# Output weights in another order of loading: the second half before the seventh sequence's keys, the first half behind its values

**Profiler page.** One profiled execution on the slowest core, in us unless ns is written; L12 is line 12 of the kernel. 1 busy time (PEld: TensorE's weight loads), 2 busy tenths in 40 slices (PEclk: granted clock), 3 DMA queues, 4 the chain that ended last, 5 costly groups with the idle time before them and its releaser, 6 DMA issues.

```text
span 706.6 us, 11064 instructions
## 1 busy us (share of the span) xinstructions
PE 631.2 (89%) x4217; PEld 373.1 (53%) x4217; DVE 360.5 (51%) x704; ACT 216.6 (31%) x458; POOL 195.1 (28%) x220
## 2 busy tenths in 40 slices
PE   4679999999999999899999989999989967768985
PEld 1256666664766566534444447767645435434442
DVE  2051557485656656554200542345727498873922
ACT  2325413524251353110010324554143233421011
POOL 0005045212804340420000118999801011210000
PEclk9789999999999999999999999999999999998999
DMA  8994533893687389748997463344699999999980
GB/s 289 365 383 176 192 122 120 302 322 120 229 315 267 114 300 332 278 175 284 334 389 283 141 228 120 120 172 158 233 401 402 387 374 410 407 401 408 383 353 7
DMA packets 82192, 190.66 MB, mean 270 GB/s; under 512 B 4151, under 2 KB 12359, under 8 KB 82012
## 3 DMA queue, kind: packets, MB, share of 16 engines
q1 hardware_dynamic: 80684, 184.33, 70.8%
q0 software_dynamic: 1120, 4.46, 1.8%
q10 hardware_dynamic: 336, 1.18, 0.4%
HBM read 167.53 MB, written 22.41 MB: 269 GB/s over the span
## 4 chain that ended last, share of the span: by engine, by line
PE 69%; DVE 13%; issue 6%; SPq 5%; DMA 5%; ACT 2%; POOL 0%; DVEq 0%; ACTq 0%; POOLq 0%
PE bank L759 15%; PE bank L767 8%; PE bank L727 8%; PE bank L1058 6%; PE bank L748 5%; DVE ring L1791 3%; PE bank L1001 3%; PE bank L785 2%; DMA ring<-in_w_ada 2%; DMA ring<-in_cache_k 2%; PE bank L876 2%; PE bank L1021 2%; PE bank L925 2%; PE bank L834 2%; DVE weights_low L560 2%
## 5 line engine op out<-in xcount | busy, mean ns | idle before, releaser
L560 POOL TENSOR_TENSOR weights_low<-ring,weights_high 128x512 fp32r<-128x512 f32 x80 | 100.4, 1288 | 62.8 <-PE bank L748 39.3
L759 PE MATMUL bank<-weights_high,h_high 128*128 128x512 f32 x288 | 116.2, 404 | 0.0
L759 PE MATMUL bank<-weights_high,h_low 128*128 128x512 f32 x288 | 113.7, 395 | 0.0
L1198 ACT ACTIVATE weights_high<-ring 128x1024 fp32r<-128x1024 f32 x72 | 74.0, 1054 | 95.2 <-PE bank L767 95.2
L767 PE MATMUL bank<-weights_low,h_high 128*128 128x512 f32 x288 | 87.2, 401 | 0.9 <-DVE weights_low L560 0.9
L1625 DVE TENSOR_TENSOR partial_low<-bank,partial_high 128x512 fp32r<-128x512 f32 x26 | 17.9, 689 | 106.0 <-ACT partial_high L1153 64.7
L759 PEld LDWEIGHTS bank<-weights_high,h_high 128*128 128x128 f32 x288 | 54.5, 189 | 27.6 <-issue 15.5
L1791 DVE STREAM_TRANSPOSE ring<-ring 128x1024 f32<-128x1024 f32 x48 | 55.3, 1211 | 23.5 <-DMA ring<-in_cache_k 23.4
L759 PEld LDWEIGHTS bank<-weights_high,h_low 128*128 128x128 f32 x288 | 54.6, 190 | 11.8
L767 PEld LDWEIGHTS bank<-weights_low,h_high 128*128 128x128 f32 x288 | 52.9, 188 | 14.9 <-DVE weights_low L560 3.9
L727 PE MATMUL bank<-ring,arena 128*128 128x512 f32 x128 | 58.3, 594 | 0.0
(11 more groups left out here) (224 smaller groups left out, 900.3 us busy)
## 6 DMA issues: line engine op xcount, KB each, us to landing
ring<-in_w_ada SPq DMA_DIRECT2D x12, 2048.0 KB, 13.6
ring<-in_cache_k SPq DMA_DIRECT2D x48, 512.0 KB, 12.0
ring<-in_cache_v SPq DMA_DIRECT2D x40, 512.0 KB, 10.5
ring<-in_w_ret_in SPq DMA_DIRECT2D x8, 2048.0 KB, 9.1
ring<-in_state_ret SPq DMA_DIRECT2D x32, 512.0 KB, 8.0
out_state_sample<-ring SPq DMA_DIRECT2D x32, 512.0 KB, 5.9
ring<-in_w_moba_in SPq DMA_DIRECT2D x8, 2048.0 KB, 10.8
arena<-in_cache_v SPq DMA_DIRECT2D x24, 512.0 KB, 9.0
```

The lines of the kernel that those rows point to most:

```text
L560: tensor_tensor(w_low[:, slot, k, :], ring[:, slot, k * CH:(k + 1) * CH], high[:, k, :].bitcast(F32), ALU.subtract).then_inc(low_ready[LOW ...
L759: pe.matmul(o[i][:, :], xs[p][i][:, k, :], high[:, k, :], start=k == 0 and p == 0, stop=False)
L1198: nc.scalar.activation(w_high[u[0] == "moba"][:, 2 * i:2 * i + 2, :].rearrange("p a b -> p (a b)"), w[:, 2 * i * CH:(2 * i + 2) * CH], ACT ...
```

**Timings so far.**

| what | value |
|---|---|
| time, median of 3 runs | 713.29 us (711.46 to 713.85) |
| the profiled execution | 709.09 us, its span 706.6 us |
| TensorE busy | 631.2 us, 89% of the span |
| VectorE busy | 360.5 us, 51% |
| main hardware load queue | 184.33 MB, 70.8% of 16 DMA engines |
| mean granted TensorE clock | 0.973 |

**Reference program.**

```python
def moba_mixer(h, k_past, v_past, pos0, w_in, qn_g, kn_g, w_out):
    q, k, v, g = jnp.split(h @ w_in, 4, axis=-1)
    ...   # norm of q and k; past keys and values put ahead of the new ones
    o = moba_attend(q, k_all, v_all, q_pos)          # 8 heads of 128, softmax over chosen blocks
    return (o * jax.nn.silu(g)) @ w_out, k, v        # w_out: 1024 x 1024

yp = yp + gt_p * op      # prompt rows
ys = ys + gt_s * os_     # sample rows
```

**Modification.** The load of `w_last` is issued ahead of keys 6 rather than behind them. The load of `mout` 0 moves from ahead of values 6 to behind them. On TensorE both prompt tiles of half 1 move ahead of scores 6, with the turning of the last prompt head that they need; before, they stood ahead of and behind the values product 5. The two tiles of half 0 stay ahead of the values product 6, and VectorE's adds stay where they were.

```diff
-OUT_AHEAD = {5: ((1, 0),), 6: ((0, 0), (0, 1))}
-OUT_AFTER = {5: ((1, 1),)}
+OUT_FIRST = {5: ((1, 0), (1, 1))}
+OUT_AHEAD = {6: ((0, 0), (0, 1))}
...
     for s in range(2, NS - 2):
         units += values(s) + keys(s + 2)
-    return units + [("mout", 0, 0)] + values(NS - 2) + values(NS - 1)
+    return units + values(NS - 2) + [("mout", 0, 0)] + values(NS - 1)
...
-                if (kind, a, b) == ("v", 5, 0):
+                if (kind, a, b) == ("k", 6, 0):
 
                     wait_full(sp, ("pS", MH - 1))
                     sp.dma_start(w_last, t["w_moba_out"][0].rearrange("(k p) n -> p k n", p=P)[:, :, CH:2 * CH]
...
                 if s in HEAD_AHEAD:
                     prompt_scores(HEAD_AHEAD[s])
+                if s in OUT_FIRST:
+                    for h in heads_to_turn(s):
+                        head_turned(h)
+                    out_tiles(OUT_FIRST[s])
                 for q in SCORES_AT[s][:1]:
                     sample_scores(q)
...
-                for h in heads_to_turn(s):
+                for h in heads_to_turn(s) if s not in OUT_FIRST else ():
                     head_turned(h)
...
-                out_tiles(OUT_AFTER.get(s, ()))
...
-                for c, n in OUT_AHEAD.get(s, ()):
+                for c, n in OUT_FIRST.get(s, ()) + OUT_AHEAD.get(s, ()):
                     add_to_x(("mout", c), c, (n,), 0)
                 if s == NS - 2:
                     output_rows(s)
-                for c, n in OUT_AFTER.get(s, ()):
-                    add_to_x(("mout", c), c, (n,), 0)
```

More of the change, by code:

```diff
@@ L301, in bank_plan @@
             use(("pS", HEAD_AHEAD[s]), 0)
+        if s in OUT_FIRST:
+            for h in heads_to_turn(s):
+                use(("pY", h), 3)
+            for c, n in OUT_FIRST[s]:
+                use(("row", "mout", c, n), 2 * (1 - c) + n)
         for q in SCORES_AT[s][:1]:
             use(("QK", q), 6)
-        for h in heads_to_turn(s):
+        for h in heads_to_turn(s) if s not in OUT_FIRST else ():
             use(("pY", h), 3)
@@ L328, in bank_plan @@
             g_chunk(c, (n,))
-        for c, n in OUT_AFTER.get(s, ()):
-            use(("row", "mout", c, n), 2 * (1 - c) + n)
     use(("OT", NS - 1), 5)
```

**After the run.** The kernel now needs 1.1% more time.

The changed kernel takes 720.25 us (median of 9 runs, 716.87 to 721.70). The kernel before, run beside it, takes 711.46 us (9 runs); the ratio is 1.0107, 95% interval 1.0082 to 1.0133. It is slower by about 7.6 us by this ratio, and the two medians are 8.8 us apart.

The account below looks back on a forecast made before the run. The last chain was taken to be on TensorE, released by loads from a full queue. Late first-half weights added 6 us, less a few tenths, and the other move nothing, giving 718.9 us, range 716.5 to 720.8.

Parts of the forecast that it names:

- The queue's price, 10.3 us for 4.19 MB: On the full load queue, the values 6 ahead of the first half's weights cost about 10.3 us at 402 to 414 GB/s.
- a gap in the queue that goes away: The load queue no longer waits for the values product 5; the dip was worth about 1 us, 1.2 in the landing sum.
- The strongest rival: Weights' single transfer overtakes the values' eight, landing by 668; tiles on time, 713 us; chance 0.08 for within 0.3%.
- The slack of 3 us: First half's weights landed near 665, 3 us before the tiles that use them began on TensorE at 668.04.
- the shift of 6 us: Weights land about 674, so half 0's tiles and all behind them on TensorE shift 6 us, less a few tenths.
- The other move is free and buys nothing: Second-half tiles fill TensorE's 6.54 us idle before scores 6; keys 7 still land near 659, turning ends at 664.0.

**Why the prediction was right.**

The prediction was 718.9 us, 5.6 us or 0.8% over the 713.29 us that it started from, because the first half's output weights would land 6 us too late for the tiles that use them. The time was 720.25 us, ratio 1.0107, a loss of 7.6 us. The direction, the cause and the larger part of the size held. That the time itself came out within 1.4 us is in part luck: beside the changed kernel the kernel before took 711.46 us, 1.8 us less than the value that the forecast started from, which made up for most of a term that the sum did not have (below).

**The main cause.** The load of the first half's weights stands behind the seventh sequence's values, and two prompt tiles on TensorE wait for it, with both last values products and all that ends the kernel behind them. Moving this one load alone in the kernel before cost the whole loss (720.94 us, ratio 1.0110); putting it back in the changed kernel, with everything else of the change kept, gave 712.17 us (ratio 1.0022, interval 0.9987 to 1.0057). With the loads left in the changed order and the two tiles multiplying by the other half's weights, long landed, the kernel took 712.70 us (ratio 1.0021): it is the tiles' wait, not the order as such, nor the later values.

**The queue's price, 10.3 us for 4.19 MB.** The forecast let the weights land 9.1 us later: 10.3 us for the values that now stand ahead of them, less 1.2 us for a gap in the queue that goes away. Counted from a common event ahead of this, the start of the values product 4 on TensorE, the landing moved by 9.3 us. (Issue to landing went from 9.0 to 19.2 us; that difference also holds the 0.9 us by which the issue came earlier from the same event.) The forecast took the full queue's rate as 402 to 414 GB/s; five other slices of the row that it read stand at 388 to 400, which changes the price little. The price is not exact to a microsecond: with the weights behind one half of the values, 2.1 MB, they landed 12.8 us after issue, so that the other half cost 6.4 us by the common event, where the rate gives 5.1; this difference stays open. The strongest rival, that the single load would overtake the eight on the shared queue and land by 668, did not come about: it landed near 674.4. The Trainium skill, "DMA: Bandwidth & Descriptors", section "Queues, rings and completion order", says that each DMA engine takes descriptors in the order of its ring. The landing behind the values agrees with that.

**The slack of 3 us, and the shift of 6 us.** Before, the weights landed near 665 and the tiles began at 668.04, so the forecast let 3 of the 9 us go unseen and shifted all behind the tiles by 6. Measured were a landing near 674.4 and a start at 674.62, and counted from the common event the tiles start 6.46 us later. With the weights behind one half of the values the tiles waited for no load, and the time was 714.12 us.

**The other move is free and buys nothing.** The second half's tiles ran from 631.4 to 645.4, the scores 6 ended at 649.5, and keys 7 were turned by 663.4, as forecast (631 to 645, 649, 664). With this move alone left in, the kernel took the 712.17 us given above, which can't be told from the time before. One detail was missed: the tile that used to run just ahead of the scores 7 had filled TensorE's wait for them. Without it TensorE idles 7.3 to 7.8 us there, and the scores take 5.8 to 6.6 us and not 3.66, which let the tiles start about 1 us later than before in the kernel whose load order was put back. In return the scores 6, which in the kernel before took 5.08 us behind 6.54 us of idle time, now took 3.64 us. In the changed kernel the slower scores 7 are hidden under the wait for the weights.

**The term that was missed: the clock behind the waits.** The sum took the tiles at their old 13.97 us. After the new idle time the mean granted clock is 0.61 in the scores 7 and 0.89 in the tiles, and the tiles took 15.67 us, 1.70 more; with the load order alone changed the wait was 8.38 us and they took 16.91. In all six other kernels, where the tiles stood behind no wait for a load or the two waits were filled, they took 13.90 to 14.00 us. Matmuls that filled the two waits without outlasting them brought the clock back to 1.00 and the tiles to 14.00 us, while they still started 5.8 us later than before. That kernel took 716.40 us; by the times alone its ratio (1.0058 to 1.0113) is not clear of the changed kernel's (1.0082 to 1.0133), so the trace shows this term and the times only lean to it. The Trainium skill, "TensorE: Matmul & The Clock Gate", section "What's actually happening", says that the clock has two levels, 1.2 and 2.4 GHz, set by how busy the engine has been. The mean clocks of 0.61 and 0.89 behind idle time, and 1.00 where it was filled, agree with that. The shift and this term, 6.46 + 1.70, are 8.2 us, beside a measured 7.6 us by the ratio (5.8 to 9.5 by its interval).

**What stays open.** The profiled executions differ by 9.9 us, more than the times do. 1.69 us of it is the last values product, 5.33 us rather than 3.64, which shows either value in kernels with and without a new wait ahead. The scores of the sixth sequence, which stand ahead of all that the change moves on TensorE, likewise took 3.66 us in some executions and 5.35 in others. So this difference is not put down to the change, and what sets it was not tried.

**What to carry to other kernels.**

On a queue that is full, moving a load behind others costs about the transfer of what it is moved behind (here 9 us of landing for 4.19 MB, with 1 us of a gap won back), and only the slack between its landing and its first use pays for that: read both off the trace before touching the order. Then look for who stands in program order behind the instruction that uses it. A wait on TensorE can cost more than its length: behind a wait of 5.03 us the tiles ran 1.70 us longer. So work that fills a wait should be moved away only where something else fills it.

**What the runs showed of the hardware that was not expected.**

A float32 matmul of this program stands as two instructions in TensorE's trace (14 extra ones as 28, in 12.28 us), so that a filler that is reckoned at one instruction for each matmul comes out twice as long. And the same values product took 3.64 us in some kernels and 5.33 in others with like work ahead of it (the row of the changed kernel gives a granted clock of 0.70, that of the kernel before 1.00): one profiled execution is not enough to charge such a difference to a change.
